# Retention keys first: two key tiles side by side as the input lands, then queries between the other key tiles

## The chip, the cores and the metric

The kernel runs on the 8 cores of one Trainium2 chip, each core with its own 128 rows of the sequence and no exchange between them. The metric is the device time in microseconds of the slowest core. In the profile PE is TensorE, DVE is VectorE, ACT is ScalarE, POOL is GpSimd and SP is SyncE, which issues most of the DMAs.

## The reference

Two post-norm layers over 1024 tokens of 1024 features in float32. Layer 0 mixes by retention with 4 heads, layer 1 by sliding-window attention; each is followed by a squared-ReLU MLP and a gated input embedding. The change touches only the queries and keys of the retention mixer:

```python
proj = (x @ w_in).astype(jnp.float32)
q, k, v, g = jnp.split(proj, [D_MODEL, 2 * D_MODEL, 4 * D_MODEL], axis=-1)
pos = jnp.arange(S, dtype=jnp.int32)
q = rotary(q.reshape(B, S, RET_HEADS, RET_DK), pos)
k = rotary(k.reshape(B, S, RET_HEADS, RET_DK), pos) * RET_DK ** -0.5
```

## The kernel before

Everything is held with features on the 128 partitions. A core computes the keys for all 1024 positions up to its own, and the queries for its window of 192. A float32 operand is split in two parts for TensorE: ScalarE copies the high part, VectorE subtracts it to get the low part (`wh`, `wl` for weights, `xs` for the input, `xw` for the window). A product of two operands is then high by high, high by low and low by high.

**Loads.** `chunk_plan` lists all large loads, chunks of 512 KB, in the order in which SyncE issues them into four buffers `raw`; a buffer is loaded again when `raw_lo` says that VectorE has taken its last chunk. `split` on ScalarE (line 1037 for weights, 1024 for the input) and on VectorE (line 1378) works the chunks off in the same order. Weights go to three slots `wh`/`wl`; a slot is free when `w_used` says that the first product of the next weight has begun. `ahead(job)` splits as far as the slots allow before a job's result is taken. The very first weight is loaded and split in halves.

**Jobs.** `job_plan` lists the jobs of TensorE, and `bank_plan` gives each a bank of PSUM, round the eight. A query job (`t_form`, lines 626 and 630) is one weight, one bank, 8 pairs of products with 384 and 192 columns. ScalarE copies one half of its bank out (`lo_half`), VectorE adds it to the other (`summed`, line 1389), and GpSimd turns the pair of query tiles of a head by its rotary tables (lines 508 to 513, `q_rot`). A key job is one weight and two banks of 512 positions, 8 x 2 x 3 = 48 products with 512 columns (lines 693, 696 and 697). VectorE multiplies its banks with the tables `cosb` and `sinb`: the first tile of a head into `kr` (lines 1421 and 1422), the second into `rot` (lines 1428 and 1429), which GpSimd then joins to `kr` (lines 534 and 535, `k_done`).

The order is written out in every engine's program: first the eight query jobs while `x_feat` lands between their weights, the small `rows` product, then the eight key jobs, then `scores` (line 710). For the first key job TensorE waits for each chunk of `x_feat`. VectorE waits in `scores` for all of `k_done` before it masks the first.

Of the kernel before, what the change touches and what calls it, by code (L numbers as in the profile page):

```python
# [21 lines left out]
F32 = mybir.dt.float32  # L22
# [6 lines left out]
P = 128  # L29
# [46 lines left out]

def chunk_plan():

    plan = []
# [174 lines left out]
def build(nc, given, out):  # L254
    ctx = ExitStack()
    with ctx:
# [115 lines left out]
        def sem(name):  # L372
# [8 lines left out]
        window_turns_in, turns_in, const_in, rows_in, rows_out, late_in, y_out = (  # L381
            sem(n) for n in ("window_turns_in", "turns_in", "const_in", "rows_in", "rows_out", "late_in", "y_out"))
# [58 lines left out]
        def _(sp):  # L441
# [5 lines left out]
            window_part(0)  # L447
            for n, (name, i) in enumerate(CHUNKS):
                slot, before = RAW_PLACE[n]
                if n == 0:  # L450
                    sp.dma_start(raw[slot][:, 0:HALF], given[name][i][:, 0:HALF]).then_inc(first_in, 16)
                    window_part(1)
                    sp.dma_start(raw[slot][:, HALF:CHW], given[name][i][:, HALF:CHW]).then_inc(raw_in[slot], 16)
                    for part in range(2, QUARTERS):
                        window_part(part)
                    continue
# [21 lines left out]
        def _(pool):  # L478
# [16 lines left out]
            pool.wait_ge(win_in[QUARTERS - 1], 16)  # L495
            for dst, src in ((cosb, "cos_t"), (sinb, "sin_t")):
                pool.dma_start(dst[:, HALO:S], given[src][:, HALO:S]).then_inc(window_turns_in, 16)
# [4 lines left out]
            pool.wait_ge(window_turns_in, 32)  # L502
            cw, sw = cosb[:, HALO:S], sinb[:, HALO:S]
            for h in range(RET_HEADS):
# [12 lines left out]
            pool.wait_ge(rows_set, 1)  # L517
            pool.dma_start(rows_dram, rowb[:].unsqueeze(1).broadcast_to((SWA_HEADS, CHUNK, REL))).then_inc(rows_out, 16)


            pool.wait_ge(turns_in, 32)
# [4 lines left out]
            for n in range(MASK_SLOTS):  # L526
                load_mask(n)


            for i in range(2 * RET_HEADS):  # L530
# [1468 lines left out]
```

## Time and profile before

| | |
|---|---|
| median of 3 runs | 725.59 us |
| lowest and highest run | 719.43 and 727.52 us |
| profiled execution, span of the slowest core | 716.8 us |
| spans of the eight cores | 706.7 to 716.8 us |
| own time of the profiled execution | not given |
| PE busy in the span | 664.5 us (93%) |
| PE weight loads, VectorE, ScalarE, GpSimd busy | 608.2, 527.4, 375.8, 105.3 us |
| moved by DMA | 143.22 MB, 200 GB/s in the mean |

The span runs from the first to the last instruction of a core; a run's time has more around it. Matmuls overlap in their pipeline, so their busy time is no measure of the engine's peak; the distance from one start to the next is the better one.

### The profile page before, as it was taken

What the parts mean: (1) busy time and instruction counts of PE and PEld (TensorE: products, weight loads), DVE (VectorE), ACT (ScalarE), POOL (GpSimd) and SP (SyncE); (2) the same over time, 40 slices, a digit from 0 to 9 for tenths busy, and PEclk for the clock granted to TensorE, in tenths of its full rate; (3) what the DMA queues carried; (4) which work ended last, traced back from release to release, by engine and by line L of the source; (5) the groups of instructions that cost most, each with busy time, mean ns of one, the idle gap of its engine ahead of it and who ended that gap; (6) DMA issues with size and microseconds to landing.
All of it is one profiled execution on the core that took longest, in us unless ns stands there. A gap on an engine that the chain in (4) does not pass through costs nothing.

```text
span 716.8 us, 10542 instructions; the slowest of 8 cores (706.7 to 716.8 us)
## 1 busy us (share of the span) xinstructions
PE 664.5 (93%) x3906; PEld 608.2 (85%) x3906; DVE 527.4 (74%) x790; ACT 375.8 (52%) x607; POOL 105.3 (15%) x99
## 2 busy tenths in 40 slices
PE   4989999999999799869999999999988889999997
PEld 3868888999999799858999999999988667788885
DVE  3763423788447865898879998677588787998987
ACT  4640111266435434535468766544378675878683
POOL 1757203400000441140100000000013000000000
PEclk9999999999999999999969999999999999999999
DMA  7888101177544434544777876767573975699990
GB/s 228 263 260 188 56 33 59 58 231 236 150 135 134 139 121 144 177 133 155 241 235 263 251 255 212 250 224 229 176 274 124 343 284 168 211 319 342 330 329 30
DMA packets 40451, 143.22 MB, mean 200 GB/s; under 512 B 4816, under 2 KB 5664, under 8 KB 40400
## 3 DMA queue, kind: packets, MB, share of 16 engines
q1 hardware_dynamic: 38016, 135.35, 57.7%
q0 software_dynamic: 2384, 7.20, 4.0%
q8 instruction: 31, 0.51, 0.3%
q14 instruction: 20, 0.16, 0.1%
HBM read 141.22 MB, written 1.31 MB: 199 GB/s over the span
## 4 chain that ended last, share of the span: by engine, by line
PE 45%; issue 29%; DVE 13%; DMA 5%; POOL 4%; ACT 3%; SPq 0%; DVEq 0%; ACTq 0%; POOLq 0%
PE ps L626 6%; PE ps L641 5%; PE ps L644 4%; PE ps L645 4%; DVE wl L1378 4%; PE ps L693 4%; PE ps L697 4%; PE ps L696 4%; PE ps L726 3%; PE ps L730 3%; PE ps L729 3%; PE ps L630 2%; DMA raw<-in_w_q 2%; ACT wh L1037 2%; PE ps L710 1%
## 5 line engine op out<-in xcount | busy, mean ns | idle before, releaser
L1378 DVE TENSOR_TENSOR wl<-raw,wh 128x1024 fp32r<-128x1024 f32 x185 | 234.6, 1280 | 51.9 <-ACT wh L1037 48.7
L1037 ACT ACTIVATE wh<-raw 128x1024 fp32r<-128x1024 f32 x185 | 192.7, 1054 | 120.6 <-PE ps L693 60.0
L626 PE MATMUL ps<-xw,wh 128*128 128x384 f32 x528 | 160.0, 374 | 19.5 <-DVE wl L1401 7.6
L630 PE MATMUL ps<-xw,wl 128*128 128x192 f32 x528 | 135.2, 256 | 0.0
L626 PEld LDWEIGHTS ps<-xw,wh 128*128 128x128 f32 x528 | 103.0, 195 | 22.4 <-DVE wl L1401 7.6
L630 PEld LDWEIGHTS ps<-xw,wl 128*128 128x128 f32 x528 | 104.8, 198 | 0.0
L626 PE MATMUL ps<-h,wh 128*128 128x384 f32 x256 | 73.5, 360 | 0.0
L630 PE MATMUL ps<-h,wl 128*128 128x192 f32 x256 | 64.6, 252 | 0.0
L693 PE MATMUL ps<-xs,wh 128*128 128x512 f32 x128 | 51.1, 399 | 2.8 <-DVE wl L1378 2.8
L1051 ACT ACTIVATE lo_half<-ps 128x192 f32<-128x192 f32 x98 | 31.3, 323 | 42.5 <-PE ps L630 42.4
L697 PE MATMUL ps<-xs,wl 128*128 128x512 f32 x128 | 50.5, 395 | 0.0
L696 PE MATMUL ps<-xs,wh 128*128 128x512 f32 x128 | 50.2, 392 | 0.0
L630 PEld LDWEIGHTS ps<-h,wl 128*128 128x128 f32 x256 | 48.9, 191 | 0.0
L626 PEld LDWEIGHTS ps<-h,wh 128*128 128x128 f32 x256 | 48.1, 188 | 0.0
L626 PE MATMUL ps<-y,wh 128*128 128x384 f32 x128 | 39.6, 376 | 6.9 <-DVE wl L1378 5.4
L726 PE MATMUL ps<-dec,wh 128*128 128x384 f32 (+1 forms) x128 | 43.7, 341 | 1.1 <-issue 1.1
L730 PE MATMUL ps<-dec,wl 128*128 128x384 f32 (+1 forms) x128 | 43.0, 336 | 0.0
L729 PE MATMUL ps<-dec,wh 128*128 128x384 f32 (+1 forms) x128 | 42.9, 335 | 0.0
L626 PE MATMUL ps<-us,wh 128*128 128x384 f32 x128 | 39.0, 374 | 0.0
L578 POOL TENSOR_TENSOR zlast<-zlast,pp 128x192 f32<-128x192 f32 x8 | 7.5, 940 | 179.9 <-ACT zlast L1231 179.9
L630 PE MATMUL ps<-y,wl 128*128 128x192 f32 x128 | 32.8, 256 | 0.0
L626 PEld LDWEIGHTS ps<-y,wh 128*128 128x128 f32 x128 | 24.9, 194 | 9.2 <-DVE wl L1378 5.8
(244 smaller groups left out, 1330.3 us busy)
## 6 DMA issues: line engine op xcount, KB each, us to landing
raw<-in_up SPq DMA_DIRECT2D x45, 512.0 KB, 5.5
raw<-in_down SPq DMA_DIRECT2D x43, 512.0 KB, 4.7
raw<-in_w_g SPq DMA_DIRECT2D x16, 512.0 KB, 4.6
raw<-in_x_tok SPq DMA_DIRECT2D x16, 512.0 KB, 3.9
raw<-in_w_v SPq DMA_DIRECT2D x16, 512.0 KB, 3.4
raw<-in_w_o SPq DMA_DIRECT2D x16, 512.0 KB, 3.4
raw<-in_gate SPq DMA_DIRECT2D x10, 512.0 KB, 5.6
raw_window<-in_up SPq DMA_DIRECT2D x9, 512.0 KB, 5.9
```

The lines of the kernel that those rows point to most:

```text
L626: first = pe.matmul(ps[:, b, 0:2 * WIN], wh[s][:, w], x, start=k == 0, stop=False)
L630: mm = pe.matmul(ps[:, b, WIN:2 * WIN], wl[s][:, w], x[:, 0], start=False, stop=k == chunks * KT - 1)
L641: first = pe.matmul(ps[:, b, :], xh_, w_hi, start=begin and c == a == 0, stop=False)
L693: first = pe.matmul(ps[:, b, :], wh[s][:, w], xs[:, 0, k, cut], start=k == 0, stop=False)
L696: pe.matmul(ps[:, b, :], wh[s][:, w], xs[:, 1, k, cut], start=False, stop=False)
L697: mm = pe.matmul(ps[:, b, :], wl[s][:, w], xs[:, 0, k, cut], start=False, stop=k == KT - 1)
L726: first = pe.matmul(to, wh[s][:, w], hi, start=j == 0, stop=False)
L729: pe.matmul(to, wh[s][:, w], lo, start=False, stop=False)
L730: mm = pe.matmul(to, wl[s][:, w], hi, start=False, stop=j == JT - 1)
L1037: act.activation(wh[slot][:], raw[r][:], ACT.Copy).then_inc(raw_hi, 1)
L1051: act.activation(lo_half[:, n % LO_SLOTS, :], ps[:, b, WIN:2 * WIN], ACT.Copy).then_inc(lo_out, 1)
L1378: dv.tensor_tensor(lo, src, hi.bitcast(F32), ALU.subtract).then_inc(raw_lo, 1)
```

## The change

A list `KEYS_AND_QUERIES` now sets the order on all engines: key tiles 0, 1 and 2, then four times two queries and a key tile (3 to 6), and key tile 7. `chunk_plan` loads `w_k` 0, `x_feat` 0, `w_k` 1, the other seven chunks of `x_feat`, and then the weights in the order of the jobs. Key tiles 0 and 1 are one loop over the eight chunks of `x_feat` with four banks: 12 products for each chunk. Not only the first weight but also `x_feat` 0 comes and is split in halves, and TensorE begins when the first half of `x_feat` 0 is there. The rotary tables are loaded whole behind `w_k` 2 by SyncE, and the window `xres` behind them; before, the window came first and GpSimd loaded the window's part of the tables. `rows` moves behind the last query. GpSimd turns keys and queries in the order of the jobs, and issues its seven small loads and the first three masks after the keys of head 0. On VectorE and ScalarE the same operations stand in the new order.

```diff
--- before.py
+++ after.py
@@ -74,12 +74,16 @@
+KEYS_AND_QUERIES = [("k", 0), ("k", 1), ("k", 2)]
+for pair in range(KT // 2):
+    KEYS_AND_QUERIES += [("q", 2 * pair), ("q", 2 * pair + 1), ("k", 3 + pair)]
+KEYS_AND_QUERIES += [("k", KT - 1)]
...
     plan = []
-    for k in range(KT // 2):
-        plan += [("w_q", 2 * k), ("w_q", 2 * k + 1), ("x_feat", k)]
-    plan += [("w_k", 0)] + [("x_feat", k) for k in range(KT // 2, KT)] + [("w_k", d) for d in range(1, KT)]
+    plan = [("w_k", 0), ("x_feat", 0), ("w_k", 1)] + [("x_feat", k) for k in range(1, KT)]
+    plan += [("w_" + name, i) for name, i in KEYS_AND_QUERIES[2:]]
...
-    jobs = [("q", m) for m in range(KT)] + [("rows",)]
-    jobs += [("k", d, f) for d in range(KT) for f in range(2)]
+    jobs = []
+    for name, i in KEYS_AND_QUERIES:
+        jobs += [("q", i)] if name == "q" else [("k", i, f) for f in range(2)]
+        if (name, i) == ("q", KT - 1):
+            jobs += [("rows",)]
...
                 sp.dma_start(raw[slot][:], given[name][i]).then_inc(raw_in[slot], 16)
-                if (name, i) == ("x_feat", KT - 1):
+                if (name, i) == ("w_k", 2):
 
                     for dst, src in ((cosb, "cos_t"), (sinb, "sin_t")):
-                        sp.dma_start(dst[:, 0:HALO], given[src][:, 0:HALO]).then_inc(turns_in, 16)
+                        sp.dma_start(dst[:], given[src]).then_inc(turns_in, 16)
+                    for part in range(QUARTERS):
+                        window_part(part)
...
+            turned_keys(0)
...
             for n in range(MASK_SLOTS):
                 load_mask(n)
...
+            turned_queries(0)
+            turned_keys(1)
+            turned_queries(1)
+            turned_queries(2)
+            turned_keys(2)
+            turned_queries(3)
+
+
+            pool.wait_ge(rows_set, 1)
+            pool.dma_start(rows_dram, rowb[:].unsqueeze(1).broadcast_to((SWA_HEADS, CHUNK, REL))).then_inc(rows_out, 16)
+            turned_keys(3)
...
+            def keys(ds):
+
+                first_keys = ds[0] == 0
+                banks, slots = {(d, f): bank(("k", d, f)) for d in ds for f in range(2)}, {}
                 for k in range(KT):
...
+                    for n, d in enumerate(ds):
+                        if k == 0:
+                            slots[d] = chunk()
+                        if first_keys and d == 0 and k == KT // 2:
+
+                            pe.wait_ge(raw_lo, 1)
+                        if first_keys and d == 0 and k > 0:
+
+                            pe.wait_ge(raw_lo, CHUNKS.index(("x_feat", k)) + 1)
+                        s, w = slots[d], slice(k * P, (k + 1) * P)
+                        for f in range(2):
+                            if first_keys and d == k == 0:
+                                if f == 0:
+                                    pe.wait_ge(x_first_lo, 1)
+                                else:
+                                    pe.wait_ge(raw_lo, 2)
+                            b, cut = banks[d, f], slice(f * HALF, (f + 1) * HALF)
+                            first = pe.matmul(ps[:, b, :], wh[s][:, w], xs[:, 0, k, cut], start=k == 0, stop=False)
+                            if f == 0 and (n == k == 0 or (n > 0 and k == KT - 1)):
+
+                                first.then_inc(w_used, 1)
+                            pe.matmul(ps[:, b, :], wh[s][:, w], xs[:, 1, k, cut], start=False, stop=False)
+                            mm = pe.matmul(ps[:, b, :], wl[s][:, w], xs[:, 0, k, cut], start=False, stop=k == KT - 1)
+                            if k == KT - 1:
+                                mm.then_inc(bank_full[b], 1)
+
+            keys([0, 1])
+            for name, i in KEYS_AND_QUERIES[2:]:
+                if name == "q":
+                    query_rows(i)
+                else:
+                    keys([i])
+                if (name, i) == ("q", KT - 1):
+                    rows()
...
+            for hi_done, n, to, src, hi, lo_done in (
+                    (first_hi, 1, wl[0][:, 0:HALF], raw[0][:, 0:HALF], wh[0][:, 0:HALF], first_lo),
+                    (raw_hi, 1, wl[0][:, HALF:CHW], raw[0][:, HALF:CHW], wh[0][:, HALF:CHW], raw_lo),
+                    (x_first_hi, 1, xs[:, 1, 0, 0:HALF], raw[1][:, 0:HALF], xs[:, 0, 0, 0:HALF], x_first_lo),
+                    (raw_hi, 2, xs[:, 1, 0, HALF:S], raw[1][:, HALF:S], xs[:, 0, 0, HALF:S], raw_lo)):
+                dv.wait_ge(hi_done, n)
+                dv.tensor_tensor(to, src, hi.bitcast(F32), ALU.subtract).then_inc(lo_done, 1)
+            split(NTH["w_k", 2])
             for i in range(QUARTERS):
```

Left out are the same reorderings on ScalarE and VectorE after the first loads, and functions that only got a name.

The queue of SyncE at the very start of the program, before. `xres` is the window, `raw0` to `raw3` are the four buffers:

```order
L444 DMA xres_63<-in_x_win 128x384
L451 DMA raw0_55<-in_w_q 128x512
L444 DMA xres_63<-in_x_win 128x384
L453 DMA raw0_55<-in_w_q 128x512
L444 DMA xres_63<-in_x_win 128x384 x2
L466 DMA raw1_56<-in_w_q 128x1024
L466 DMA raw2_57<-in_x_feat 128x1024
L466 DMA raw3_58<-in_w_q 128x1024
L466 DMA raw0_55<-in_w_q 128x1024 [waits raw_lo]
```

And after:

```order
L459 DMA raw0_55<-in_w_k 128x512
L460 DMA raw0_55<-in_w_k 128x512
L459 DMA raw1_56<-in_x_feat 128x512
L460 DMA raw1_56<-in_x_feat 128x512
L471 DMA raw2_57<-in_w_k 128x1024
L471 DMA raw3_58<-in_x_feat 128x1024
L471 DMA raw0_55<-in_x_feat 128x1024 [waits raw_lo]
L471 DMA raw1_56<-in_x_feat 128x1024 [waits raw_lo]
```

The four window loads are gone from the start, and both first chunks come in halves.

VectorE where the queries end and the first key tile is turned, before. `wl` is the low part of a weight, `summed` a query, `kr` the keys:

```order
L1378 TENSOR_TENSOR wl0_52<-raw1_56,wh0_49 128x1024 [waits raw_hi]
L1389 TENSOR_TENSOR summed_75<-ps,lo_half_64 128x192 [waits lo_out,bank_full7]
L1407 COPY rowb_74<-ps 16x192 [waits bank_full0]
L1378 TENSOR_TENSOR wl1_53<-raw2_57,wh1_50 128x1024 [waits rows_set,raw_hi,turns_in]
L1421 TENSOR_TENSOR kr_133<-ps,cosb_105 128x512 [waits bank_full1]
L1422 TENSOR_TENSOR kr_133<-ps,sinb_106 128x512
L1421 TENSOR_TENSOR kr_133<-ps,cosb_105 128x512 [waits bank_full2]
L1422 TENSOR_TENSOR kr_133<-ps,sinb_106 128x512
L1378 TENSOR_TENSOR wl2_54<-raw3_58,wh2_51 128x1024 [waits raw_hi]
```

VectorE after, from the turning of key tile 2 over queries 0 and 1 to the turning of key tile 3:

```order
L1452 TENSOR_TENSOR kr_133<-ps,cosb_105 128x512 [waits bank_full4]
L1453 TENSOR_TENSOR kr_133<-ps,sinb_106 128x512
L1452 TENSOR_TENSOR kr_133<-ps,cosb_105 128x512 [waits bank_full5]
L1453 TENSOR_TENSOR kr_133<-ps,sinb_106 128x512
L1415 TENSOR_TENSOR wl2_54<-raw1_56,wh2_51 128x1024 [waits raw_hi]
L1426 TENSOR_TENSOR summed_75<-ps,lo_half_64 128x192 [waits lo_out,bank_full6]
L1415 TENSOR_TENSOR wl0_52<-raw2_57,wh0_49 128x1024 [waits raw_hi]
L1426 TENSOR_TENSOR summed_75<-ps,lo_half_64 128x192 [waits lo_out,bank_full7]
L1415 TENSOR_TENSOR wl1_53<-raw3_58,wh1_50 128x1024 [waits raw_hi]
L1459 TENSOR_TENSOR rot_110<-ps,sinb_106 128x512 [waits k_done,bank_full0]
L1460 TENSOR_TENSOR rot_110<-ps,cosb_105 128x512
```

The low part of a key weight (`wl2`, then `wl0` and `wl1` for queries) now stands between the turning of a key tile and the sums of two queries.

## Rows read from the trace of the kernel before

**Rows 1.** Spans of cores 0 and 7, and granted clock.

```profile
core 0: 716.8 us, clock 0.979
...
core 7: 716.8 us, clock 0.975
```

**Rows 2.** Products of `scores` on cores 0, 4 and 7: first and last start.

```profile
L710 PE MATMUL ps<-qr,kr x128: 324/326/326, 132.2 to 223.6; 128*128 128x192 f32 x128
...
L710 PE MATMUL ps<-qr,kr x128: 324/326/326, 125.0 to 216.5; 128*128 128x192 f32 x128
...
L710 PE MATMUL ps<-qr,kr x128: 324/326/326, 128.7 to 220.0; 128*128 128x192 f32 x128
```

**Rows 3.** Engines in one stretch, core 7: busy (instructions), clock, DMA share.

```profile
50.00:128.00 78.00, 77.79 (x334) 62.63 (x335) 27.98 (x39) 10.33 (x12) 28.61 (x29) 1.00 0.33 88
```

**Rows 4.** Waits of TensorE up to 52 us, core 7: total, times, longest.

```profile
PE ps L626 <- DVE wl L1401: 7.6, 1, 7.6
...
PE ps L626 <- DVE wl L1378: 4.7, 3, 2.5
...
PE ps L693 <- DVE wl L1378: 2.8, 2, 1.5
```

**Rows 5.** Query products in order of time, core 0: start, us.

```profile
16.66 0.57 PE L626 MATMUL ps<-xw,wh 128*128 128x384 f32 x1
...
17.19 0.57 PE L626 MATMUL ps<-xw,wh 128*128 128x384 f32 x1
...
18.13 0.36 PE L626 MATMUL ps<-xw,wh 128*128 128x384 f32 x1
...
18.41 0.36 PE L626 MATMUL ps<-xw,wh 128*128 128x384 f32 x1
```

**Rows 6.** Query products in order of time, core 7.

```profile
13.98 0.36 PE L626 MATMUL ps<-xw,wh 128*128 128x384 f32 x1
...
18.64 0.48 PE L626 MATMUL ps<-xw,wh 128*128 128x384 f32 x1 [2.51 <-DVE wl L1378]
```

**Rows 7.** High halves of two key weights in order of time, core 7.

```profile
61.98 1.06 ACT L1037 ACTIVATE wh<-raw 128x1024 fp32r<-128x1024 f32 x1 [10.04 <-PE ps L693]
...
73.18 1.06 ACT L1037 ACTIVATE wh<-raw 128x1024 fp32r<-128x1024 f32 x1 [10.14 <-PE ps L693]
```

**Rows 8.** First loads as ScalarE takes them, core 7.

```profile
6.21 0.63 ACT L1061 ACTIVATE wh<-raw 128x512 fp32r<-128x512 f32 x1 [2.03 <-DMA raw<-in_w_q]
...
8.33 0.63 ACT L1064 ACTIVATE wh<-raw 128x512 fp32r<-128x512 f32 x1 [0.17 <-DMA raw<-in_w_q]
...
11.25 1.06 ACT L1037 ACTIVATE wh<-raw 128x1024 fp32r<-128x1024 f32 x1 [1.39 <-DMA raw<-in_w_q]
```

**Rows 9.** A halved low half on VectorE, core 7.

```profile
6.87 0.69 DVE L1401 TENSOR_TENSOR wl<-raw,wh 128x512 fp32r<-128x512 f32 x1 [2.10 <-ACT wh L1061]
```

**Rows 10.** Key product at half rate, chain that ended last, core 0.

```profile
53.88 0.43 PE ps L693
```

**Rows 11.** DMA issues up to 52 us, core 7: count, KB, median us to landing.

```profile
raw<-in_x_feat SPq DMA_DIRECT2D x8, 512.0 KB, 5.6
```

**Rows 12.** VectorE's groups up to 140 us, core 7: busy, mean ns | idle.

```profile
L1378 DVE TENSOR_TENSOR wl<-raw,wh 128x1024 fp32r<-128x1024 f32 x17 | 23.0, 1356 | 6.3 <-ACT wh L1037 6.2
...
L1428 DVE TENSOR_TENSOR rot<-ps,sinb 128x512 f32<-128x512 f32 x8 | 5.5, 686 | 27.7 <-PE ps L697 27.7
```

**Rows 13.** GpSimd's first operation of two query pairs in order of time.

```profile
21.47 1.41 POOL L508 TENSOR_TENSOR qr<-summed,cosb 128x192 f32<-128x192 f32 x1 [9.61 <-DVE summed L1389]
...
27.84 1.64 POOL L508 TENSOR_TENSOR qr<-summed,cosb 128x192 f32<-128x192 f32 x1
```

**Rows 14.** GpSimd's groups of the key rotation up to 140 us, core 7.

```profile
L535 POOL TENSOR_TENSOR kr<-kr,rot 128x512 f32<-128x512 f32 x8 | 13.5, 1692 | 0.0
...
L534 POOL TENSOR_TENSOR kr<-kr,rot 128x512 f32<-128x512 f32 x8 | 10.5, 1309 | 50.1 <-DVE rot L1429 50.1
```

**Rows 15.** First masked scores on VectorE in order of time, core 7.

```profile
135.03 1.02 DVE L1450 TENSOR_TENSOR decayed<-ps,masks 128x384 f32<-128x384 f32 x2 [1.23 <-POOL kr L535]
```

More of the change, by code:

```diff
@@ L667, in own, with window_ready @@
                 return x[:, k, 0, x.shape[3] - OWN:], x[:, k, 1, x.shape[3] - OWN:]
-            def first_ready(k):
+            def window_ready(k):
                 pe.wait_ge(win_lo, 1 + k // (KT // QUARTERS))
-                if k == KT // 2:
-                    pe.wait_ge(raw_lo, 1)
-            for m in range(KT):
-                t_form([("q", m)], 1, window, ready=first_ready if m == 0 else None)
-            b = bank(("rows",))
-            pe.wait_ge(rows_in, 32)
-            pe.matmul(ps[0:SWA_HEADS, b, 0:REL], t5[:], oneh[:], start=True, stop=True).then_inc(bank_full[b], 1)
@@ L683, in _, with query_rows @@
-            for d in range(KT):
-                banks = [bank(("k", d, f)) for f in range(2)]
-                s = chunk()
-                for k in range(KT):
-                    if d == 0:
-                        pe.wait_ge(raw_lo, CHUNKS.index(("x_feat", k)) + 1)
-                    w = slice(k * P, (k + 1) * P)
-                    for f, b in enumerate(banks):
-                        cut = slice(f * HALF, (f + 1) * HALF)
-                        first = pe.matmul(ps[:, b, :], wh[s][:, w], xs[:, 0, k, cut], start=k == 0, stop=False)
-                        if f == k == 0:
-                            first.then_inc(w_used, 1)
-                        pe.matmul(ps[:, b, :], wh[s][:, w], xs[:, 1, k, cut], start=False, stop=False)
-                        mm = pe.matmul(ps[:, b, :], wl[s][:, w], xs[:, 0, k, cut], start=False, stop=k == KT - 1)
-                        if k == KT - 1:
-                            mm.then_inc(bank_full[b], 1)
+            def query_rows(m):
+                t_form([("q", m)], 1, window, ready=window_ready if m == 0 else None)
@@ L1006, in _ @@
         def _(act):
-            done = [1, 1]
+            done = [2, 1]
             warmed = [0]
@@ L1358, in _ @@
         def _(dv):
-            done, step = [1, 1], [0]
+            done, step = [2, 1], [0]
             def chain(ins):
@@ L1396, in _, with turned, query @@
                 dv.tensor_tensor(xw[:, k, 1, :], xres[:, k, :], xw[:, k, 0, :].bitcast(F32), ALU.subtract).then_inc(win_lo, 1)
-                if i < 2:
-                    h, hi_done, lo_done = ((slice(0, HALF), first_hi, first_lo), (slice(HALF, CHW), raw_hi, raw_lo))[i]
-                    dv.wait_ge(hi_done, 1)
-                    dv.tensor_tensor(wl[0][:, h], raw[0][:, h], wh[0][:, h].bitcast(F32), ALU.subtract).then_inc(lo_done, 1)
-            for m in range(KT):
+            dv.wait_ge(turns_in, 32)
+            def turned(d):
+                h, half = divmod(d, 2)
+                for f in range(2):
+                    job, c = ("k", d, f), slice(f * HALF, (f + 1) * HALF)
+                    if f == 0:
+                        ahead(job)
+                    b = full(dv, job)
+                    if half == 0:
+                        dv.tensor_tensor(kr[:, 2 * h, c], ps[:, b, :], cosb[:, c], ALU.mult)
+                        dv.tensor_tensor(kr[:, 2 * h + 1, c], ps[:, b, :], sinb[:, c], ALU.mult).then_inc(free(job), 1)
+                    else:
+                        i = 2 * h + f
+                        if i >= 2:
+                            dv.wait_ge(k_done, 2 * (i - 1))
+                        dv.tensor_tensor(rot[:, i % 2, 0, :], ps[:, b, :], sinb[:, c], ALU.mult)
+                        dv.tensor_tensor(rot[:, i % 2, 1, :], ps[:, b, :], cosb[:, c], ALU.mult).then_inc(free(job), 1)
+            def query(m):
                 if m >= 4 and m % 2 == 0:
```

96 lines of the change are left out of this document (42 added, 54 removed).

## Prediction

> **What bounds the kernel now.** I read the spans of the cores first: the two slowest cores, 0 and 7, both take 716.8 us [rows 1]. No time of its own is given for this profiled execution; three timed runs took 719.43 to 727.52 us with a median of 725.59, so the span plus what lies around it sits near their lower end. The sum below is made against core 7's span and carried over to the median as a difference.
>
> Next I looked for where the stage that the change touches ends. It is everything ahead of the first product of `scores` (line 710). That product starts at 132.2, 125.0 and 128.7 us on cores 0, 4 and 7 [rows 2], so the stage is about 18% of the span. What is left from there to the end is 716.8 - 128.7 = 588.1 us on core 7 and 584.6 us on core 0. The change rewrites none of that code.
>
> In the stage TensorE is the bound, but only late. Between 50 and 128 us it is busy for 77.79 of 78 us, while the DMA engines are at a third [rows 3]. Before that it waits: in its waits up to 52 us it stood idle 7.6 us for the first half of the first weight, 4.7 us for later query weights and 2.8 us at the two key jobs [rows 4], 15.1 us in all. Some of the rest ran at half rate. Core 0's pairs of query products (lines 626 and 630) start 0.53 us apart until nearly 18 us and 0.28 us apart after it [rows 5]; that is TensorE at 1.2 GHz and then at 2.4 GHz. Core 7 already had a 0.36 us product of this kind at 14 us, but was back at half rate soon after it had stood idle for 2.51 us [rows 6].
>
> So the queries are short jobs on large weights: a job is 8 pairs, 8 x 0.28 = 2.24 us, for each 512 KB. A key job is 11.20 us for the same 512 KB: the high halves of consecutive key weights, each released by the first product of the next job, start at 61.98 and 73.18 us [rows 7]. Divided by its 48 products that is 0.233 us each. The kernel before starts with the jobs that need most bytes for each microsecond of TensorE.
>
> **The floor of the stage.** 8 key jobs are 8 x 11.20 = 89.6 us and 8 query jobs 8 x 2.24 = 17.9 us, together 107.5 us at the full clock. The change keeps all of it. It can only move the start, the waits and the half-rate time, which on core 7 are 128.7 - 107.5 = 21.2 us.
>
> **The start.** PE now needs both halves of `w_k` 0 to have gone through ScalarE and VectorE, because these work in program order, and then the first half of `x_feat` 0: three 256 KB transfers. On core 7 the first query half, with 448 KB issued up to and with it, had landed at 6.21 us; the second, with 896 KB, at 8.33 us [rows 8]. 768 KB by straight line is 6.21 + (768-448)/(896-448) x 2.12 = 7.7 us. Add 0.63 us on ScalarE [rows 8], 0.69 us on VectorE [rows 9] and 0.2 us of handing over: TensorE starts at 9.2 us, against 7.6 now. The bounds are 8.0 us (the halves come as early as the first one did) and 11.0 us (they share with the 1 MB queued behind them and come when 1.25 MB had come before).
>
> The first six products at half rate take 6 x 0.43 us [rows 10] = 2.6 us, to 11.8. `w_k` 1 ends 1.5 MB; the query weight that ended 1.75 MB landed at 11.25 us [rows 8], so about 10.3, plus 1.06 on ScalarE [rows 8] and 1.36 us on VectorE [rows 12]: ready at 12.7. **Gap: 0.9 us** (0 to 2.5).
>
> **Two key tiles together.** 2 x 48 = 96 products, 22.4 us at the full clock, 12 for each `x_feat` chunk: 2.8 us at the full clock and 5.2 at half. The supply is faster. With four raw buffers, one is used again after landing (5.6 us from issue in the median [rows 11]) plus the same 1.06 and 1.36: 8.0 us per four chunks, 2.0 us each. VectorE's 1.36 us per chunk is under 2.8 too. So after the first two chunks I put the wait for `x_feat` at nothing. If a chunk took 3.3 us, it would be 0.5 x 7 = 3.5 us.
>
> **Half rate.** I take TensorE at 1.2 GHz from its start to about 17.5 us, as on core 0 [rows 5], which had also begun its products before 10 us. Half of 17.5 - 9.2 - 0.9 = 7.4 us is lost: **3.7 us**. If it is let go as early as on core 7, before 14 us [rows 6], it is 1.5 to 2. The pair of tiles then ends at 9.2 + 0.9 + 22.4 + 3.7 = 36.2 us.
>
> **The alternating jobs.** 6 x 11.20 + 17.9 = 85.1 us, if no job waits. The tight place is the key tile after two queries. Its weight slot is released as the first of the two begins; PE wants it 2 x 2.24 = 4.48 us later. From that moment ScalarE needs 1.06 us, while VectorE is turning the last key tile: four operations of 0.69 us [rows 12], begun some 0.7 us before the release, end at 2.1 us; then the low half, 1.36 us, ends at 3.5. The margin is 1.0 us at each of four such places. I cost them at nothing. GpSimd also now stands between: VectorE's query sums 4 and 6 wait for its query rotations. It needs 6.37 us for a pair of queries [rows 13] and 24.0/4 = 6.0 us for a head's keys [rows 14]; counted through its queue with ten DMA issues, pair 0 ends near 62 us and is wanted near 79, pair 1 near 78 and wanted near 95. Nothing. The full turn tables and the window (1.75 MB) queue ahead of `w_q` 0; at 2.0 us per 512 KB they land near 32 us, while the first is wanted at 36 and the window by TensorE at 47. Nothing; if late, keys turn later and eight banks give another 10 us.
>
> Half a microsecond goes to the `rows` product and joins. **Scores start at 36.2 + 85.1 + 0.5 = 121.8 us**, 6.9 us earlier on core 7.
>
> **The tail.** The last key tile ends the stage in both kernels, and GpSimd's last rotation, which ends at 135.0 us where VectorE's first masked score begins [rows 15], follows it as before. So the shift is passed on whole, with no wait late in its place. The weights for `g` are read ahead in both. Core 7 then ends at 121.8 + 588.1 = 709.9 us and core 0 at 706.4. The forecast is 725.59 - 6.9 = **718.7 us**.
>
> **Rivals.** (1) *The clock comes early.* If TensorE is at 2.4 GHz from about 13.5 us and the start is at 8.5, 2 + 0.7 us more go: 716.0 us. For it: core 7's own start. Against: core 0. It also takes in core 0's late start; its gain would be 10 us.
>
> (2) *The first stretch stays slow, fed by landing chunks.* TensorE is now tied to each `x_feat` chunk eight times instead of waiting for whole weights. If each chunk came later than its 2.8 us of work, the engine would fall back as core 7 did after 2.51 us idle: half rate until the end of the loads at 27 us would cost (27 - 17.5)/2 = 4.8 us more, so 723.5 us. Against it: at half rate a chunk is 5.2 us of work and arrives in 2.0, so the engine is then never idle. The Trainium skill, "TensorE: Matmul & The Clock Gate", section "HAM oscillation — how this bites in real kernels", speaks against this change: a loop whose work on each K tile is shorter than the wait for the next falls back to the slow clock at every tile, and it advises finishing K-contiguous work between waits. By that rule it would be this rival, by the supply row above it isn't.
>
> (3) *Slower: the weight after two queries comes late.* VectorE's chain of 3.5 us would have to pass 4.48 us. GpSimd works beside it there: the low half takes 1.36 us in the mean, more beside a rotation. Should all five operations take 1.8 times as long, the chain ends at 4.12 x 1.8 - 0.7 = 6.7 us, each of the four places waits 2.2 us, and with 2 us for a clock that falls back once it is 11 us: 725.6 - 6.9 + 11 = 729.7 us. It decides from 1.0 us of delay, and turns the gain into a loss from 2.7 us each. Against it: in the key stage these operations already ran beside GpSimd at these means. The Trainium skill, "GPSIMD Engine Reference", section "1. Specifications", says that GpSimd's SBUF ports are shared with VectorE, which suffers where it has two SBUF inputs. The low halves are such operations; what that has cost is within the means above.
>
> (4) *It does nothing*, because the slowest core is set by its later clock: core 7 and core 0 end together though they enter scores 3.5 us apart. But each carries its shift; only chance in the 588 us can hide it: 725 us.
>
> **Chances.** Forecast 0.50, (1) 0.25, (2) 0.10, (3) 0.06, (4) 0.09. The timed runs alone spread over 8 us, so a measurement can hardly tell under 1% (7.3 us) from no change, and the forecast of 6.9 lies just inside. With two fifths of the forecast's case and nearly all of (1) past it, faster by over 1% is 0.42; slower by over 1% is 0.04; the rest, 0.54, is within. The range for 8 in 10 is 714.5 to 724.5 us: it takes in (1), (2) and the bounds of start, gap and supply.
>
> **What would show it.** Right: TensorE's first product (new line 716) at 8.5 to 10 us, one gap before the second tile, no gap over 0.3 us from then to scores, products 0.43 us apart until about 17 and 0.23 after, the third key tile at 36, scores at 120 to 123 us on all eight cores and closer together than the 7 us of before, and the later stages' length unchanged. Wrong: TensorE waiting for VectorE at the key tiles after queries, for `x_feat` at one chunk after another, or a stretch from scores to the end that grew by what the start gave.

## The result, and the profile after

| | before | changed | ratio of times, 95% |
|---|---|---|---|
| first chip | 724.01 us (4 runs) | 714.85 us, 710.53 to 715.84 (4 runs) | 0.9887, 0.9841 to 0.9934 |
| second chip | 718.71 us (12 runs) | 713.3 us, 710.69 to 717.62 (10 runs) | 0.9927, 0.9906 to 0.9949 |

In some runs the cores of one die are slower at a lower granted clock: one of the 12 runs of the kernel before, 761.23 us, and one of the four of e6 below, 721.51 us, stand outside the ratios for this. Both intervals lie below 1: the changed kernel is faster, by 9.2 us on the first chip and 5.4 us on the second. The forecast was 6.9 us less. Its 718.7 us rested on 725.59 us for the kernel before, which on the same chip and with one more run had a median of 724.01; of the 3.9 us between forecast and measurement 1.6 come from there.

The spans of the profiled execution (its own time 715.84 us), all eight cores:

```profile
core 0: 702.4 us, clock 0.987
core 1: 709.5 us, clock 0.975
core 2: 709.3 us, clock 0.978
core 3: 704.5 us, clock 0.983
core 4: 712.0 us, clock 0.961
core 5: 714.0 us, clock 0.958
core 6: 704.5 us, clock 0.988
core 7: 707.5 us, clock 0.985
```

Cores 0 and 7 are 14.4 and 9.3 us shorter than in [rows 1], but the slowest is now core 5. The products of `scores`, cores 0, 4 and 7 (first and last start):

```profile
L743 PE MATMUL ps<-qr,kr x128: 324/326/326, 119.7 to 211.0; 128*128 128x192 f32 x128
...
L743 PE MATMUL ps<-qr,kr x128: 324/326/326, 120.0 to 211.4; 128*128 128x192 f32 x128
...
L743 PE MATMUL ps<-qr,kr x128: 324/326/326, 122.1 to 213.5; 128*128 128x192 f32 x128
```

Against [rows 2] the three cores are 12.5, 5.0 and 6.6 us earlier. Over all eight cores the first of these products moved from 127.9 us in the mean (125.0 to 132.2) to 120.9 (119.7 to 122.1). The waits of TensorE from the start to `scores`, core 7 (total, times, longest):

```profile
PE ps L716 <- DVE xs L1436: 8.7, 1, 8.7
PE ps L716 <- DVE wl L1415: 1.0, 1, 1.0
```

In place of the waits of [rows 4], 15.1 us in all, there are two, 9.7 us in all: the start and the second tile's weight. From there on no wait is left. The first products on core 7, in order of time, show both, and the rate:

```profile
7.20 0.63 ACT L1093 ACTIVATE xs<-raw 128x512 fp32r<-128x512 f32 x1 [1.75 <-DMA raw<-in_x_feat]
7.86 0.69 DVE L1436 TENSOR_TENSOR xs<-raw,xs 128x512 fp32r<-128x512 f32 x1 [1.68 <-ACT xs L1093]
...
8.70 0.76 PE L716 MATMUL ps<-xs,wh 128*128 128x512 f32 x1 [8.70 <-DVE xs L1436]
...
10.18 1.06 ACT L1070 ACTIVATE wh<-raw 128x1024 fp32r<-128x1024 f32 x1 [1.25 <-DMA raw<-in_w_k]
...
12.55 0.80 PE L716 MATMUL ps<-xs,wh 128*128 128x512 f32 x1 [0.96 <-DVE wl L1415]
...
16.99 0.63 PE L720 MATMUL ps<-xs,wh 128*128 128x512 f32 x1
17.42 0.62 PE L721 MATMUL ps<-xs,wl 128*128 128x512 f32 x1
17.84 0.43 PE L716 MATMUL ps<-xs,wh 128*128 128x512 f32 x1
18.11 0.40 PE L720 MATMUL ps<-xs,wh 128*128 128x512 f32 x1
```

TensorE begins at 8.70 us and waits once more, for `w_k` 1. The products start 0.43 us apart until 17.8 us, which is 1.2 GHz, and 0.23 apart after it. On the other cores the half rate ended between 12 and 16.5 us, core 7 is the last.

To see where the 7.0 us came from, I split the time to `scores` in each kernel into the start (the first real product), the waits after it, the 107.5 us of the floor, and what is then left: products at half rate, the `rows` product, joins and gaps too short to be listed as waits. Means of eight cores, us:

| kernel | start | waits after | left over | scores |
|---|---|---|---|---|
| before, two profiles | 7.0, 7.0 | 5.9, 4.9 | 7.5, 7.7 | 127.9, 127.1 |
| changed, two profiles | 9.3, 9.6 | 0.5, 0.5 | 3.7, 3.2 | 120.9, 120.8 |
| first `x_feat` whole (e1) | 10.8 | 0.0 | 3.1 | 121.4 |
| one tile first (e2) | 9.2 | 1.8 | 4.3 | 122.9 |
| queries in a row (e3) | 9.3 | 0.5 | 3.9 | 121.2 |
| window first (e4) | 12.6 | 0.1 | 3.3 | 123.5 |
| longer turns (e5) | 9.3 | 6.8 | 5.0 | 128.5 |
| busy from the start (e6) | 9.2 | 2.0 | 2.1 | 120.7 |
| e6 and `w_k` 1 in halves (e7) | 9.0 | 2.4 | 2.3 | 121.1 |
| `w_k` 1 in halves (e8) | 9.1 | 0.3 | 3.3 | 120.2 |
| before, busy from the start (b1) | 8.7 | 7.5 | 4.7 | 128.4 |
| e6, e7 and e3 together (e9) | 9.3 | 2.1 | 2.1 | 121.0 |

The change pays 2.3 us at the start, and wins 5.5 us of waits and 3.8 us of what is left over, most of it half rate. In the changed kernel this last part can be divided: from the first query product to the scores every core takes 0.95 us more than the full-rate products (`rows` and joins), and the rest, 2.7 us in the mean of the first profile and 2.2 of the second, lies in the three key tiles before it. Two profiles of one kernel differ by 0.1 and 0.8 us in the last column; a difference of half a microsecond is therefore no finding, and one of 2 is.

### The profile page after: what moved, and what is told of

The parts are those of the page before. It is cut to its first block, busy times and chain, and to the rows that moved or that the text cites. A ratio compares the mean times of both kernels' runs of the same rounds, so it can differ in the third digit from the quotient of the medians.

```text
span 714.0 us, 10549 instructions; the slowest of 8 cores (702.4 to 714.0 us)
## 1 busy us (share of the span) xinstructions
PE 669.1 (94%) x3906; PEld 613.4 (86%) x3906; DVE 527.2 (74%) x791; ACT 377.3 (53%) x608; POOL 98.4 (14%) x97
## 4 chain that ended last, share of the span: by engine, by line
PE 53%; issue 28%; DVE 12%; ACT 3%; POOL 2%; DMA 2%; DVEq 0%; SPq 0%; ACTq 0%; POOLq 0%
PE ps L638 7%; PE ps L653 6%; PE ps L656 5%; PE ps L657 5%; PE ps L716 4%; PE ps L720 4%; PE ps L721 4%; PE ps L642 3%; PE ps L759 3%; PE ps L763 3%; PE ps L762 3%; DVE wl L1415 3%; PE ps L743 1%; ACT wh L1070 1%; DMA raw<-in_x_feat 1%
## 5 line engine op out<-in xcount | busy, mean ns | idle before, releaser
L1070 ACT ACTIVATE wh<-raw 128x1024 fp32r<-128x1024 f32 x185 | 193.0, 1053 | 103.9 <-PE ps L638 73.8
L638 PE MATMUL ps<-xw,wh 128*128 128x384 f32 x528 | 153.4, 363 | 8.1 <-DVE xw L1684 3.3
L642 PE MATMUL ps<-xw,wl 128*128 128x192 f32 x528 | 132.3, 251 | 0.0
L638 PEld LDWEIGHTS ps<-xw,wh 128*128 128x128 f32 x528 | 99.1, 188 | 10.5 <-issue 4.4
L642 PEld LDWEIGHTS ps<-xw,wl 128*128 128x128 f32 x528 | 100.8, 191 | 0.2
L716 PE MATMUL ps<-xs,wh 128*128 128x512 f32 x128 | 51.7, 404 | 9.7 <-DVE xs L1436 9.7
L720 PE MATMUL ps<-xs,wh 128*128 128x512 f32 x128 | 51.6, 403 | 0.0
L716 PEld LDWEIGHTS ps<-xs,wh 128*128 128x128 f32 x128 | 24.6, 192 | 16.4 <-issue 10.0
```

The source lines that it names most:

```text
L638: first = pe.matmul(ps[:, b, 0:2 * WIN], wh[s][:, w], x, start=k == 0, stop=False)
L642: mm = pe.matmul(ps[:, b, WIN:2 * WIN], wl[s][:, w], x[:, 0], start=False, stop=k == chunks * KT - 1)
L716: first = pe.matmul(ps[:, b, :], wh[s][:, w], xs[:, 0, k, cut], start=k == 0, stop=False)
L720: pe.matmul(ps[:, b, :], wh[s][:, w], xs[:, 1, k, cut], start=False, stop=False)
L1070: act.activation(wh[slot][:], raw[r][:], ACT.Copy).then_inc(raw_hi, 1)
```

## The experiments

The place where scores start is the measure, since a single run's time is known only to a few microseconds.

**The first chunk whole (e1).** The first chunk of `x_feat` is loaded and split in one piece:

```diff
-                if n < 2:
+                if n < 1:
...
-                                if f == 0:
-                                    pe.wait_ge(x_first_lo, 1)
-                                else:
-                                    pe.wait_ge(raw_lo, 2)
+                                if f == 0:
+                                    pe.wait_ge(raw_lo, 2)
```

> The changed kernel, but x_feat 0 is loaded and split whole; only w_k 0 is halved. Theory A (the gain is made by giving TensorE products for the bytes that have landed, so the stage up to the scores is start + waits + half-rate time + 107.5 us): TensorE starts about 1.3 us later (0.63 and 0.69 us of a half become 1.06 and 1.23 us of a whole, and the second half's landing counts), at about 11.0 us instead of 9.7; but the gap before the second tile (0.4 to 1.5 us) closes by as much, so the scores start at 121 to 122 us in the mean of the cores against 120.9. Rival B (the halved loads are what gained, most of the 7 us): the scores start at 124 us or later.

Measured: start 10.8 instead of 9.3 us, scores at 121.4, time 713.61 us in one run. The halved load gives TensorE its first product 1.5 us earlier, and at most 0.5 us of it, no more than two profiles differ, reach the scores; the rest is taken back in the 0.5 us of the gap, which is gone here, and in half rate.

**One tile first (e2).** `w_k` 1 comes behind all of `x_feat`, and each key tile is a loop of its own:

```diff
-    plan = [("w_k", 0), ("x_feat", 0), ("w_k", 1)] + [("x_feat", k) for k in range(1, KT)]
+    plan = [("w_k", 0)] + [("x_feat", k) for k in range(KT)]
...
-            keys([0, 1])
+            keys([0])
```

> The changed kernel, but key tile 0 alone runs over the landing x_feat chunks, and w_k 1 is loaded behind the last of them; the rest of the order stays. Theory A: 6 products a chunk are 1.4 us at the full clock against 2.0 us of supply, so TensorE waits before nearly every chunk from the moment it is at 2.4 GHz; tile 0 ends with the last chunk at about 25 us and seven tiles and eight queries follow (96.8 us): scores at 121.7 us if the clock stays up, to 124 if it falls back: 1 to 3 us later than the changed kernel's 120.9. Rival C (two tiles side by side are what makes the gain; one tile is as bad as the queries first were): 127 us, as before the change.

Measured: scores at 122.9, 2.0 us later, time 715.21 us in one run. The waits of TensorE on core 0 up to the scores:

```profile
PE ps L716 <- DVE xs L1436: 9.9, 1, 9.9
PE ps L716 <- DVE xs L1415: 2.0, 2, 1.0
```

The second line is TensorE waiting for chunks of `x_feat`, which the changed kernel never does. With one tile a chunk is 1.4 us of work at the full clock, with two it is 2.8, and a chunk comes about every 2 us. So two tiles side by side are worth 2 us here, in waits and in half rate.

**Queries in a row (e3).** The list is keys 0 to 2, all eight queries, keys 3 to 7, with GpSimd's calls in that order:

```diff
-for pair in range(KT // 2):
-    KEYS_AND_QUERIES += [("q", 2 * pair), ("q", 2 * pair + 1), ("k", 3 + pair)]
-KEYS_AND_QUERIES += [("k", KT - 1)]
+KEYS_AND_QUERIES += [("q", m) for m in range(KT)] + [("k", d) for d in range(3, KT)]
```

> The changed kernel, but the eight queries follow key tile 2 in a row and key tiles 3 to 7 come after them; GpSimd turns keys 0, then all queries, then keys 1 to 3. Theory A with the queues: TensorE needs 2.24 us for a query but GpSimd 5 to 6.4 us for two, and VectorE's sums 4 and 6 wait for it with the low halves of later weights queued behind; TensorE waits 1 to 4 us in this row, scores at 122 to 125 us. Rival D (alternating is only another spelling, the weights are read ahead anyway): 120.9 us, as the changed kernel.

Measured: scores at 121.2, time 712.61 us in one run, and on core 7 one single wait up to the scores:

```profile
PE ps L711 <- DVE xs L1431: 10.2, 1, 10.2
```

The wait that I had expected in the row of queries did not come: from 45 to 63 us their products follow 0.14 us apart. So eight queries in a row do not starve by themselves. In the kernel before they stood at the very start, with the input landing between their weights and nothing read ahead; which of the two starved them, e3 does not tell. Alternating them with key tiles is worth 0.3 us, which is nothing.

**The window first (e4).** The four parts of the window are issued ahead of `w_k` 0:

```diff
+            for part in range(QUARTERS):
+                window_part(part)
             for n, (name, i) in enumerate(CHUNKS):
```

> The changed kernel, but the four loads of the window (0.75 MB) are issued ahead of w_k 0. Theory A: everything at the start waits for these bytes: at 260 to 300 GB/s 2.5 to 3 us, so TensorE starts at 12 to 13 us and the scores at 123.3 to 124 us, later by as much as the start. Rival E (the stage is bound elsewhere, or the time after the change is chance of the clock): the scores stay at 120.9 us.

Measured: start 12.6, scores at 123.5, 2.6 us later, time 715.19 us in one run. The start is later by 3.3 us and the scores by 2.6, since gap and half rate shrink by 0.7. The order of the first loads is worth that much. Against the 127.1 and 127.9 us of the kernel before, which also loads its window first, 3.6 to 4.4 us of the gain are left: that part comes from the rest of the change taken together.

**The two kernels again (c1, c2).** On a second chip, the kernel before with one profile, and the changed one in three rounds.

> The kernel before, unchanged, for a second trace. In its first trace the stage from the first product on the layer-1 hidden tiles to the end took 103.0 us on all eight cores at a granted clock of 0.99 to 1.00; in the changed kernel's it took 103.0 to 105.2 us on six cores and 114.6 us on two at 0.81, and 104.2 to 104.8 us in the mean in four variants. If that is chance of the clock (theory A: the change gains in the first stage and touches nothing later), this trace shows cores over 103.0 us in the last stage too, 104 us or more in the mean, and the scores again at 127 to 129 us in the mean. If the changed start really costs 1.5 us later (rival F), all eight cores show 103.0 again.

> The changed kernel, unchanged, for a second trace and more timed rounds. Theory A: scores at 120.5 to 121.5 us in the mean, the last stage at 103 to 105 us in the mean and none of the cores at 114.6; ratio to before 0.987 to 0.992. If cores at 0.81 in the last stage belong to this kernel, they show again.

Measured: scores at 127.1 and 120.8, times 721.1 us (one run; 718.71 us is the median of 12) and 713.3 us, ratio 0.9927 (0.9906 to 0.9949). The first stage repeats. What comes behind it, below.

**Longer turns (e5).** VectorE multiplies each key bank by a table twice more, into a spare place: four operations of 0.69 us more for each key tile, which makes the chain ahead of the next weight 2.76 us longer.

```diff
                     b = full(dv, job)
+                    for _ in range(2):
+                        chain(dv.tensor_tensor(spare, ps[:, b, :], cosb[:, c], ALU.mult))
```

> The changed kernel with two idle products (512 columns, PSUM by table into spare room) ahead of each half's turning on VectorE, four a key tile, some 3 us more. It measures the margin at the key tile after two queries. In the changed kernel the low half of that weight is ready 1.2 us before TensorE wants it. Theory A with that margin: TensorE waits 1.6 to 2.2 us at each of four places, the scores come 6.5 to 9 us later, at 127.5 to 130 us, and the gain of the whole change is gone. If the weight is ready much earlier than I read it (rival G: the margin is another), they stay under 124 us.

Measured: scores at 128.5, time 725.74 us in one run. The waits on core 0:

```profile
PE ps L716 <- DVE xs L1436: 9.8, 1, 9.8
PE ps L716 <- DVE wl L1415: 5.8, 4, 1.8
```

TensorE now waits at exactly the four key tiles that follow two queries, 1.82, 1.48, 1.47 and 1.05 us on core 0. On all eight cores the middle two waits are 1.47 or 1.48 us, and they give the margin of the changed kernel: 2.76 - 1.47 = 1.3 us. The first place waits 1.8 to 3.3 us over the cores, probably because the longer turns of the three key tiles before it add up there; that was not tested. The changed kernel's own trace says the same. Core 5, the last of the four turning operations, the low half of the key weight and the key tile's first product, in order of time:

```profile
62.96 0.68 DVE L1460 TENSOR_TENSOR rot<-ps,cosb 128x512 f32<-128x512 f32 x1
63.56 1.41 DVE L1415 TENSOR_TENSOR wl<-raw,wh 128x1024 fp32r<-128x1024 f32 x1
...
66.19 0.42 PE L716 MATMUL ps<-xs,wh 128*128 128x512 f32 x1
```

The weight is ready at 64.97 and wanted at 66.19 us: 1.2 us to spare (1.2 to 1.4 over the first three places and all cores), where the prediction worked out 1.0.

**Busy from the start (e6).** 24 instructions multiply the constant `average` by itself into bank 7, which nothing uses yet, so that TensorE is busy before the first real product:

```diff
+            pe.wait_ge(const_set, 1)
+            for _ in range(WARM):
+                pe.matmul(ps[:, BANKS - 1, 0:P], average[:], average[:], start=True, stop=True)
             keys([0, 1])
```

> The changed kernel with 24 idle products (128x128, float32, on a constant) on TensorE ahead of the first key product, from about 1.2 us on, so that it has been active before the first load lands. Theory A (3.0 us or so of the start is half rate, which activity ends): the first key products still start at 9.3 to 9.8 us, now 0.23 us apart from 9 or 10 us on, the first six end near 11 us, the wait for w_k 1 grows to 1.3 us, and the pair ends 1.5 to 2 us earlier: scores at 119 to 119.5 us in the mean against 120.9. Rival H: the clock is not up by then, or falls back at the wait for w_k 1, and nothing is gained: 120.9 us.

Measured: scores at 120.7, 0.1 to 0.2 us earlier and not the 119 to 119.5 expected, 712.85 us in the median of 4 runs, ratio 0.9901 (0.9877 to 0.9926). Products and two steps of the supply, core 7, in order of time:

```profile
9.32 0.47 PE L717 MATMUL ps<-xs,wh 128*128 128x512 f32 x1
9.64 0.39 PE L721 MATMUL ps<-xs,wh 128*128 128x512 f32 x1
...
10.34 1.06 ACT L1074 ACTIVATE wh<-raw 128x1024 fp32r<-128x1024 f32 x1 [0.66 <-DMA raw<-in_w_k]
...
11.43 1.23 DVE L1419 TENSOR_TENSOR wl<-raw,wh 128x1024 fp32r<-128x1024 f32 x1 [1.03 <-ACT wh L1074]
...
12.71 0.50 PE L717 MATMUL ps<-xs,wh 128*128 128x512 f32 x1 [1.29 <-DVE wl L1419]
```

The half rate is gone, from 9.3 us on. (On cores 1 and 2 it came back for about 3 us behind waits of 1.71 and 1.99 us. Without these two the scores are at 120.5 us, where the same six cores have 120.8 and 120.7 in the changed kernel. On cores 1, 4 and 7 the added products ended 0.3 to 0.9 us after the first chunk was ready, but those cores then waited 1.3 to 1.7 us for `w_k` 1 all the same.) But TensorE is through with the first tile's products sooner, and `w_k` 1 becomes ready at the same time as before, 12.7 us against 12.55: the products wait 1.3 us for it, where they had waited 1.0. Core 7 itself gains 1.3 us, since it had been at half rate for longest, but in the mean of the cores the waits grow by 1.5 us and the rest shrinks by 1.1 to 1.6. Half rate and waits covered each other.

**The second weight in halves (e7, e8).** `w_k` 1 is loaded and split in halves like `w_k` 0, in e7 with the warm products and in e8 without:

```diff
-                if n < 2:
-                    half_in = (first_in, x_first_in)[n]
+                if n < 3:
+                    half_in = (first_in, x_first_in, second_in)[n]
...
+                    (second_hi, 1, wl[1][:, 0:HALF], raw[2][:, 0:HALF], wh[1][:, 0:HALF], second_lo),
+                    (raw_hi, 3, wl[1][:, HALF:CHW], raw[2][:, HALF:CHW], wh[1][:, HALF:CHW], raw_lo)):
```

> The kernel with the 24 products ahead of the first key tile, and now w_k 1 also loaded and split in halves, so that its first half is ready about 1.6 us earlier (half of ScalarE's 1.06 and VectorE's 1.23 us, and a 256 KB landing instead of 512 KB). Theory A (with the clock up from the start, the supply of data sets the first 15 us, not one weight): the gap before the second tile's products shrinks from about 1.3 us to 0.3, but the next chunk, x_feat 1, is not ready before 14.5 us, so TensorE waits 1.5 to 2 us there instead; scores start at 120.0 to 120.7 us in the mean, 0 to 0.7 earlier than with the warm products alone (120.7). Theory B (the wait for w_k 1 is the only thing left that costs): scores start at 119.1 to 119.5 us, and no gap over 0.3 us at x_feat 1.

> The changed kernel with w_k 1 loaded and split in halves, and nothing else. Theory A (half rate and the supply cover each other): the gap of 0.4 to 2 us that cores 0, 1, 4, 5 and 7 had before the second tile is gone, but the products are at half rate there and the scores start as before within half a microsecond, 120.4 to 120.9 us in the mean. Theory B (the gap is a cost of its own, 0.5 to 1 us in the mean): scores start at 119.8 to 120.3 us.

Measured: e7 scores at 121.1, time 713.14 us; e8 scores at 120.2, time 710.6 us, one run each (these two, b1 and e9 ran on a third chip). The e7 scores are later than either theory expected, but the wait is where theory A put it: it has moved to the next chunk, on core 7:

```profile
12.16 0.40 PE L725 MATMUL ps<-xs,wl 128*128 128x512 f32 x1
12.45 1.06 ACT L1064 ACTIVATE xs<-raw 128x1024 fp32r<-128x1024 f32 x1 [1.76 <-DMA raw<-in_x_feat]
13.54 1.22 DVE L1426 TENSOR_TENSOR xs<-raw,xs 128x1024 fp32r<-128x1024 f32 x1 [2.11 <-ACT xs L1064]
...
14.82 0.50 PE L720 MATMUL ps<-xs,wh 128*128 128x512 f32 x1 [2.26 <-DVE xs L1426]
```

On this core the 12 products of the first chunk now run without a gap over 0.3 us, and then TensorE waits 2.26 us for `x_feat` 1. So it is the supply, whichever chunk is next, that sets the first 15 us. The e8 scores lie in the range of the rival, but the table gives the reason: its waits shrank by only 0.2 us, and 0.2 to 0.5 us of the difference is an earlier start, on which this edit has no hold. I count e8 as not told apart.

**The kernel before, busy from the start (b1).** The same 24 instructions ahead of its first query job.

> The kernel before with 24 products of the constant `average` into an unused bank ahead of the first query job, so that TensorE's clock is up when the queries begin. Theory A (the queries wait for their weights, at any rate): the waits inside the query stretch grow by what the faster products give; scores start at 126.5 to 128 us in the mean (127.9 and 127.1 in the two profiles of before). Theory B (much of the kernel's slow start was the clock at half rate, and the key tiles first only fixed that): scores start at 124 to 125.5 us.

Measured: scores at 128.4, time 720.49 us in one run. 2.8 to 3.1 us of half rate went, 1.6 to 2.7 us of waits came. The run has a flaw: the added products run until about 8.5 us and push the start from 7.0 to 8.7. Without that the scores would be near 126.7 at best. Also then the clock alone doesn't explain the slow start of the kernel before.

**Together (e9).** e7 with the order of e3.

> A version put together from what the runs so far point to: the warm products, w_k 1 in halves, and all eight queries in a row behind key tile 2. Theory A (each is worth 0 to 0.7 us at the scores): scores start at 120.0 to 121.0 us in the mean, time 711 to 714 us, a ratio to before of 0.988 to 0.993, not to be told from the changed kernel. Theory B (they add up, since each takes away another wait): scores start at 118.5 to 119.5 us and the ratio is 0.986 or less.

Measured: scores at 121.0, 712.78 us in the median of 4 runs, ratio to the kernel before there 0.9897 (0.9855 to 0.9939). Nothing adds up; no version here is better than the changed kernel by more than can be measured.

## Why the prediction was right, and where its steps missed

The time, 714.85 us, lies beyond the forecast's 718.7 and also beyond rival (1)'s 716.0. By the rows it was rival (1)'s case only in part: on seven cores the full rate came between 12 and 16.5 us, near its 13.5, but on core 7, for which the sum was made, at 17.8; TensorE started at 9.3 us in the mean, not 8.5; and the gain that it took from an earlier clock does not show in e6.

**The bound and the floor: right.** The waits and half-rate time at the front were what could be moved, and 107.5 us of products stayed.

**The start, 9.2 us: right.** 8.7 us on core 7, 9.3 and 9.6 us in the mean of the cores (7.8 to 11.6). **The gap, 0.9 us:** 0.5 us in the mean, 1.0 on core 7, 1.5 on core 0.

**Half rate, 3.7 us: the step that failed.** As a number it was near: on core 7 the three key tiles lost 4.0 us beyond the gap, in the mean of the cores 2.7, and the half rate ended between 12 and 17.8 us, on seven cores before the 17.5 I had taken. (My 0.5 us for `rows` and joins was too small: 0.95.) Worse was that I added it to the gap as a cost of its own, and priced rival (1) with 2 us for an earlier clock. e6 had the full clock from the first product, on six of the cores without a fall behind it, and gained 0.1 to 0.2 us: the supply of the first chunks stands behind both terms. The sum came out right because gap and half rate, 4.6 us in the sum, fill together the time until the supply is ahead: 5.0 us on core 7 and 3.2 in the mean of the first chip, and in e6, with the full clock on six cores, still 3.1.

**No wait from then on: right.** None over 0.3 us on any core, with a margin of 1.2 to 1.4 us where I had 1.0, so rival (3) did not come; e5 shows that the mechanism is real, at 1.5 us a place once the chain is 2.76 us longer. **The alternation at nothing:** right as a cost, and e3 shows that it brings nothing either.

**Rival (2), slow while fed by chunks:** it did not come. A chunk was 2.8 us of work and TensorE never waited for `x_feat`. e7 shows the fall that it was built on. There four cores waited 2.33 to 2.65 us for `x_feat` 1, and their products were at half rate again behind it; on core 0:

```profile
12.12 0.40 PE L725 MATMUL ps<-xs,wl 128*128 128x512 f32 x1
15.16 0.79 PE L720 MATMUL ps<-xs,wh 128*128 128x512 f32 x1 [2.65 <-DVE xs L1426]
15.76 0.63 PE L724 MATMUL ps<-xs,wh 128*128 128x512 f32 x1
16.18 0.63 PE L725 MATMUL ps<-xs,wl 128*128 128x512 f32 x1
```

The cores that waited 1.07 to 2.26 us stayed at the full rate there; in e6 two had fallen behind 1.71 and 1.99 us, and in e9 core 2 kept the full rate behind 2.68 us, so the length of the wait alone doesn't tell. The Trainium skill, "TensorE: Matmul & The Clock Gate", section "HAM oscillation — how this bites in real kernels", describes this fall after waits for a K tile; e7 agrees for a wait once, and the changed kernel avoids it by having more work than wait in each tile.

**GpSimd: earlier than counted.** Pair 0 of the queries was turned at 57.5 us (62 expected) and pair 1 at 75.4 (78), core 7. I had priced a pair, six operations, at 6.37 us from [rows 13]. Here the two pairs took 4.5 and 3.5, as most operations took 0.6 us and few 1.6; on core 7 for example (in order of time):

```profile
72.50 0.59 POOL L519 TENSOR_TENSOR qr<-summed,sinb 128x192 f32<-128x192 f32 x1
...
102.50 1.58 POOL L518 TENSOR_TENSOR qr<-summed,cosb 128x192 f32<-128x192 f32 x1
```

In the kernel before 89 of the 192 such operations were of the slow kind, in the changed one 24; the last section says what stood beside them. The window was on ScalarE from 28.9 us, its last part at 30.9, where I had 32. **Scores on core 7 at 121.8:** 122.1. The spread of the cores fell from 7.2 to 2.4 us, as foreseen.

**The rest unchanged: missed.** From the scores to the end the eight cores took 583.6 us in the mean before and 587.0 after. Core 7 got 2.7 us shorter (588.1 to 585.4), cores 4 and 5 took 592.0 and 593.2. Most of the difference lies in the last stage, from layer 1's first product with `h` to the end: 103.0 us on all eight cores before, after 103.0 to 105.2 on six, and 114.6 and 114.5 on cores 4 and 5. A stretch of it on core 5 (PE, weight loads, DVE, ACT, POOL busy, clock, DMA share, GB/s), before:

```profile
640.00:660.00 20.00, 20.00 (x92) 16.26 (x91) 18.11 (x18) 14.17 (x18) 0.00 (x0) 1.00 1.01 341
```

and after:

```profile
640.00:660.00 20.00, 20.00 (x80) 16.68 (x79) 17.28 (x17) 13.24 (x16) 0.00 (x0) 0.81 1.00 329
```

TensorE is busy all the time in both and works off 80 instead of 92 records, at a granted clock of 0.81. It came again on cores 4 and 5 in the profile of c2 (114.6 us on both), where theory A of c2 had ruled it out, and in none of the nine other kernels with the keys first, where the last stage took at most 107.1 us. Of the nine other runs of c2 none had a core with a mean clock under 0.96, and neither had any of the eleven of the kernel before beside them. But two more runs of the changed kernel on the first chip had such a pair, cores 2 and 3: mean clocks 0.961 and 0.961 in the run of 714.07 us, 0.961 and 0.959 in that of 715.62, against 0.961 and 0.958 here. They have no trace, so that it was the last stage there too is not shown. In all three the pair was the slowest, and the fourth run, without one, took 710.53 us. And one run of the kernel before, 723.16 us, beside the first four experiments, had cores 6 and 7 at 0.955 and 0.950, and they were its slowest. So the pair is not bound to two certain cores, and such mean clocks are not the changed kernel's alone; what sets it stays open. Without cores 4 and 5 the first profile's longest span would have been 709.5 us in place of 714.0.

Nor are 103.0 us on all eight cores a mark of the kernel before: in its second profile (c1) the last stage took 103.0 to 107.5 us, 104.3 in the mean, as theory A of c1 had it. There may be a smaller loss as well. Over the ten profiles with the keys first (e5 left out) the time from the scores to the end was 586.3 us in the mean, over the three in the old order 584.7. Without the four cores at 0.81 the ten have 585.9, so 1.2 us of the 7 are given back, 0.4 of them in the last stage (103.9 us in the mean of the three, 104.3 of the ten). The three in the old order differ by 2.1 us among themselves (583.6 to 585.7), so this is not shown beyond their spread.

Rival (4), the slowest core set by its later clock, was half met: on the first chip cores 4 and 5 hid part of the gain, but not all of it.

**The difference of 6.9 us.** 7.0 us at the scores on the first chip and 6.3 on the second; in the times 9.2 and 5.4. By the cores' mean spans on the second chip, 711.5 us before (11 runs) and 706.6 after (10 runs), it is 4.9 us, less than at the scores; the 1.2 us above go the same way. The 9.2 us of the first chip are within its interval, 0.66% to 1.59% of 724 us or 4.8 to 11.5 us.

## What to carry to other kernels

Start with the jobs that do the most work per byte that still has to land, and put two of them on each landing chunk if one is less work than the distance between chunks: here that was worth 2 us, and the whole change 7. Half rate and waits for data in the same stretch are not two costs; only the later of supply and engine counts, so before warming the clock ask what would be waited for instead. Work off what comes behind a gain in several runs before calling the rest unchanged.

## What the hardware showed that I had not expected

GpSimd's 128x192 operation took about 0.6 or 1.6 us in one trace, and its 128x512 operation 1.3 or 2.3: two steps one microsecond apart. What stood beside them tells them apart. Up to the scores, over the eight cores of the changed kernel, each of the 24 slow 128x192 and the 48 slow 128x512 operations ran beside 1.1 us or more of one of VectorE's low halves of 128x1024; the 168 fast 128x192 ones had 0.2 us of one beside them at most, and 40 of the 48 fast 128x512 ones 0.3 at most. The low half took 1.23 us alone and beside 128x192 operations only, 1.41 to 1.76 beside 128x512 ones, and 2.3 in eight cases where one of each kind ran. Core 7, in order of time:

```profile
63.97 1.30 POOL L510 TENSOR_TENSOR kr<-kr,rot 128x512 f32<-128x512 f32 x1 [6.52 <-DVE rot L1460]
64.94 1.42 DVE L1415 TENSOR_TENSOR wl<-raw,wh 128x1024 fp32r<-128x1024 f32 x1
65.22 2.29 POOL L511 TENSOR_TENSOR kr<-kr,rot 128x512 f32<-128x512 f32 x1
```

The Trainium skill, "GPSIMD Engine Reference", section "1. Specifications", says that the two share SBUF ports; the numbers of both engines agree with it. And the granted clock of TensorE stayed at 0.81 for over 110 us on two cores, while the other two cores of their die were at 1.00 (cores 6 and 7, the same stretch of 640 to 660 us).
